# First slab of the output projection multiplied unsplit, and the sixth weight slab loaded behind the fifth

## The edit

Slab 0 is no longer split. Eight fp32 products take it as it landed, with the attention's rows in fp32: two ahead of the last doubling and one behind it, in place of the idle products, one behind the first product of the group norm, four behind the second. Its high and low halves, and those of the attention's rows, are no longer made. The first product of the wave's end and the one after it move to other PSUM banks in the second wave, since banks 4 and 5 now gather the output. Slab 5 no longer waits for slab 0 to be used, and is issued right behind slab 4.

```diff
@@ loads
         def slab(l):
             n = slab_size(l)
-            if l == RING:
-                sp.wait_ge(slab_used, 1)
             if l > RING:
                 sp.wait_ge(slab_used, l - RING + 1)
...
         sp.wait_ge(xt_ready, 2 * STEPS)
         slab(RAW + 1)
+        slab(RING)
...
-        for l in range(RING, L_FF + 6):
+        for l in range(RING + 1, L_FF + 6):
             slab(l)
@@ ScalarE
-            ac.activation(mix_hi[:, 0:CC, 0:OT], banks[:, 7, ...], ACT.Copy).then_inc(amix_hi, 1)
+            ac.activation(mix_at[:, :, 0:OT], banks[:, 7, ...], ACT.Copy).then_inc(amix_ready, 1)
...
-            if i in (STEPS - 2, STEPS - 1):
-                wait_landed(ac, 0)
-                ac.wait_ge(state_ready, 2)
-                for q in range(2):
-                    x = slice(SLAB // 4 * (2 * (i % 2) + q), SLAB // 4 * (2 * (i % 2) + q + 1))
-                    ins = ac.activation(slab_high_half(0)[:, x], slab_raw(0)[:, x], ACT.Copy)
-                ins.then_inc(slab_hi, 1)
@@ VectorE
-        first_low_half(0)
-        first_low_half(1)
         chain_s(NB - 2)
@@ TensorE
+        def whole_out(k, m):
+            at_cols = slice(k * D + m * AW, k * D + (m + 1) * AW)
+            return mm(banks[0:NC, 5 - m, :], mix_at[:, k, :], slab_raw(0)[:, at_cols], k == 0, False)
...
             if i == STEPS - 1:
-                pe.wait_ge(amix_lo, 1)
-                keep_clock(WARM_CHAIN + 2, cst[:, 0:128])
+                pe.wait_ge(amix_ready, 1)
+                pe.wait_ge(scr_ready, 4)
+                wait_landed(pe, 0)
+                whole_out(0, 0)
+                whole_out(0, 1)
         def beside_doubling(i):
             if i == STEPS - 1:
-                keep_clock(WARM_CHAIN, cst[:, 0:128])
+                whole_out(1, 0)
...
         mm(banks[:, 7, 0:CC * NC], const("centre"), yy...).then_inc(gnc_ps, 1)
-        slab_ready(0)
-        out_part(0, 0, mix_hi, slab_high_half, True, False)
+        whole_out(1, 1)
         pe.wait_ge(gn_sq, 1)
         mm(banks[:, 0, ...], const("heads"), gtmp).then_inc(gnv_ps, 1)
-        for m in range(2):
-            if m:
-                out_part(0, m, mix_hi, slab_high_half, True, False)
-            out_part(0, m, mix_hi, slab_low_half, False, False)
-            ins = out_part(0, m, mix_lo, slab_high_half, False, False)
-        ins.then_inc(slab_used, 1)
+        whole_out(2, 0)
+        whole_out(2, 1)
+        whole_out(3, 0)
+        whole_out(3, 1).then_inc(slab_used, 1)
```

More of the change, by code:

```diff
@@ L241, in layer @@
     with ExitStack() as low:
-        first_high = sb(low, "first_high", [P, SLAB], F32R)
-    with ExitStack() as low:
         last_low = sb(low, "last_low", [P, SLAB], F32R)
@@ L269, in layer @@
         low_up_hi = sb(early, "low_up_hi", [P, AW], F32R)
[L271 to L276, removed]
+    with ExitStack() as early:
+        sb(early, "before_slab", [P, 4 * CC * XC])
+        first_slab = sb(early, "first_slab", [P, SLAB])
     r2c = ExitStack()
@@ L300, in layer @@
     rqm = ExitStack()
-    mix_hi = sb(rqm, "mix_hi", [P, KT, NC], F32R)
-    mix_lo = sb(rqm, "mix_lo", [P, KT, NC], F32R)
+    mix_at = sb(rqm, "mix_at", [P, CC, NC])
+    mix_hi = sb(rqm, "mix_hi", [P, CC, NC], F32R)
+    mix_lo = sb(rqm, "mix_lo", [P, CC, NC], F32R)
     rqm.close()
@@ L343, in slab_low_half @@
     def slab_low_half(l):
-        return slab_place(l, first_low, slab_lows, late_low, last_low)
+        return slab_place(l, None, slab_lows, late_low, last_low)
     def slab_high_half(l):
-        return s_hi[:, (l - 1) % HIGH, :] if l else first_high[:, :]
+        return s_hi[:, (l - 1) % HIGH, :]
     def wait_landed(engine, l):
@@ L486, in layer @@
     a_pt = sem("a_pt")
-    amix_hi = sem("amix_hi")
     s_max = sem("s_max")
@@ L491, in layer @@
     s_prob = sem("s_prob")
-    smix_hi = sem("smix_hi")
     tok_ps = sem("tok_ps")
@@ L527, in layer @@
     a_scores = sem("a_scores")
+    amix_ready = sem("amix_ready")
+    smix_ready = sem("smix_ready")
     a_norm = sem("a_norm")
-    amix_lo = sem("amix_lo")
     s_score = sem("s_score")
@@ L534, in layer @@
     s_own = sem("s_own")
-    smix_lo = sem("smix_lo")
     at_ps = sem("at_ps")
@@ L578, in tok_bank, with u_bank, wt_bank @@
         return 4 + (i + 2 * (n % 2)) % 3
+    def u_bank(w):
+        return (5, 0)[w]
+    def wt_bank(w):
+        return (4, 1)[w]
     def spread_bank(c):
@@ L922, in att_mix @@
             ac.wait_ge(a_pv, H)
-            ac.activation(mix_hi[:, 0:CC, 0:OT], banks[:, 7, 0:CC * OT].rearrange("p (c t) -> p c t", c=CC), ACT.Copy)\
-                .then_inc(amix_hi, 1)
-            own(amix_hi)
+            ac.activation(mix_at[:, :, 0:OT], banks[:, 7, 0:CC * OT].rearrange("p (c t) -> p c t", c=CC), ACT.Copy)\
+                .then_inc(amix_ready, 1)
+            own(amix_ready)
         def sample_exp():
@@ L938, in sample_mix @@
             ac.wait_ge(s_sum, 1)
-            ac.activation(mix_hi[:, 0:CC, OT:NC], banks[:, 6, 0:CC].unsqueeze(2), ACT.Copy).then_inc(smix_hi, 1)
-            own(smix_hi)
+            ac.activation(mix_at[:, :, OT:NC], banks[:, 6, 0:CC].unsqueeze(2), ACT.Copy).then_inc(smix_ready, 1)
+            own(smix_ready)
         def tok_copies(n):
@@ L982, in wave_end @@
                 ac.wait_ge(s_ps, 2 * w)
-            ac.activation(nu[:, :], banks[:, 5, :], ACT.Copy, scale=-1.0).then_inc(nu_ready, 1)
+            ac.activation(nu[:, :], banks[:, u_bank(w), :], ACT.Copy, scale=-1.0).then_inc(nu_ready, 1)
             ac.wait_ge(nu_ready, 2 * w + 1)
             ac.wait_ge(wt_ps, w + 1)
-            ac.activation(wt[:, w, :], banks[:, 4, :], ACT.Copy).then_inc(wt_ready, 1)
+            ac.activation(wt[:, w, :], banks[:, wt_bank(w), :], ACT.Copy).then_inc(wt_ready, 1)
             own(wt_ready)
@@ L1314, in scale @@
             own(a_norm)
[L1316 to L1320, removed]
         def sample_score():
@@ L1344, in sample_heads @@
             own(s_own)
[L1346 to L1350, removed]
         def across(x):
@@ L1478, in own_scores @@
             own(scr_ready)
[L1480 to L1485, removed]
         def beside_halving(i):
@@ L1507, in beside_doubling @@
                 old_state(0)
-                sample_low()
             if i == 7:
@@ L1515, in beside_doubling @@
                 chain_s(1)
-                att_low()
                 link(tt(vown[:, :, :], vown[:, :, :], cols("gn_b").unsqueeze(2).broadcast_to([P, CC, NC]), ALU.add))
@@ L1553, in slab_low @@
             n = split_size(l)
-            ve.wait_ge(slab_hi, l + 2)
+            ve.wait_ge(slab_hi, l)
             tt(slab_low_half(l)[:, 0:n], slab_raw(l)[:, 0:n], slab_high_half(l)[:, 0:n].bitcast(F32), ALU.subtract)\
@@ L1563, in _ @@
         link(tt(yy[:, :, :], yy[:, :, :], vown[:, :, :], ALU.add))
-        ve.tensor_copy(mix_hi[:, CC:KT, :], yy[:, :, :]).then_inc(mixb_ready, 1)
+        ve.tensor_copy(mix_hi[:, :, :], yy[:, :, :]).then_inc(mixb_ready, 1)
         own(mixb_ready)
-        tt(mix_lo[:, CC:KT, :], yy[:, :, :], mix_hi[:, CC:KT, :].bitcast(F32), ALU.subtract).then_inc(mixb_ready, 1)
+        tt(mix_lo[:, :, :], yy[:, :, :], mix_hi[:, :, :].bitcast(F32), ALU.subtract).then_inc(mixb_ready, 1)
         slab_low(1)
@@ L2028, in chain_s @@
             if n == 0:
-                pe.wait_ge(smix_lo, 1)
+                pe.wait_ge(smix_ready, 1)
             if n == 2:
@@ L2057, in u_block @@
                 ins.then_inc(u0_ps, 1)
-            u_block(2 * w, 5)
+            u_block(2 * w, u_bank(w))
             pe.wait_ge(xt_ready, 2 * (NLEV - 1) * (w + 1))
@@ L2065, in wave_end @@
                 c, p, hs = head(h)
-                ins = mm(banks[p, 4, quarter(c)], kktok[:, hs], xf[:, 2 + g, quarter(i)])
+                ins = mm(banks[p, wt_bank(w), quarter(c)], kktok[:, hs], xf[:, 2 + g, quarter(i)])
             ins.then_inc(wt_ps, 1)
             if w:
-                pe.wait_ge(amix_lo, 1)
+                pe.wait_ge(amix_ready, 1)
                 chain_s(2 * w)
@@ L2176, in half_product @@
             return mm(out, hi[:, k, :], wl, False, last)
+        pe.wait_ge(wt_ready, NB // 2)
         for h in range(H):
@@ L2192, in _, with out_part @@
         chain_s(NB - 1)
-        def out_part(l, m, x, half, first, last):
+        def out_part(m, x, half, last):
             for k in range(CC):
                 at_cols = slice(k * D + m * AW, k * D + (m + 1) * AW)
-                ins = mm(banks[0:NC, 5 - m, :], x[:, CC * l + k, :], half(l)[:, at_cols], first and k == 0, last and k == CC - 1)
+                ins = mm(banks[0:NC, 5 - m, :], x[:, k, :], half(1)[:, at_cols], False, last and k == CC - 1)
             return ins
         def slab_ready(l):
-            pe.wait_ge(slab_hi, l + 2)
-            pe.wait_ge(slab_lo, l + 2)
+            pe.wait_ge(slab_hi, l)
+            pe.wait_ge(slab_lo, l)
         pe.wait_ge(y_ready, 1)
@@ L2207, in _ @@
```

(33 more changed lines are left out.)

## The computation

```python
proj = x_ext @ w_in                                   # q, k, v of attention; r, k, v, w, a, g of RWKV-7
att = dilated_window_attention(q, k_all, v_all, prefix)
rw = rw_cur + (rw_prev - rw_cur) * mu_shift
def step(S, inp):                                     # RWKV-7 state, delta rule
    sa = jnp.einsum('bhvk,bhk->bhv', S, -kk_t)
    S = S * w_t[:, :, None, :] + sa[..., None] * (kk_t * a_t)[:, :, None, :] + v_t[..., None] * k_t[:, :, None, :]
    return S, jnp.einsum('bhvk,bhk->bhv', S, r_t)
y = group_norm(y) * gn_w + gn_b                       # per head
y = (y + bonus) * g
mixed = jnp.concatenate([att, y], axis=-1)
h = mixed @ w_out                                     # 1024 x 1024
x1 = layer_norm(ALPHA * x + h, ln1_g, ln1_b)
hu = x1 @ w_ffn_in                                    # 1024 x 5632
f = (silu(conv(gate)) * up) @ w_ffn_out               # 2816 x 1024
y = layer_norm(ALPHA * x1 + f, ln2_g, ln2_b)
```

## The kernel as it stood

| | |
|---|---|
| time, median of 3 runs | 407.22 us (406.54 to 416.5) |
| the profiled execution's own time | 405.26 us |
| its span, slowest core | 402.6 us (cores 397.9 to 402.6) |
| TensorE matmul busy | 379.7 us, 94% |
| VectorE busy | 290.8 us, 72% |
| ScalarE busy | 200.7 us, 50% |
| mean granted TensorE clock of a core | 0.986 to 0.997 |
| HBM read | 60.46 MB |
| the chain that ended last | TensorE 71%, VectorE 11%, ScalarE 8%, DMA 7%, issue 2% |

### Its profile

How to read it: one execution, slowest core, us unless ns; L and a number is a source line. 1 busy time by engine, 2 the same in 40 slices (tenths; PEclk the granted TensorE clock), 3 DMA queues, 4 the chain that set the end, 5 groups by cost and what they waited for, 6 DMA issues and landing times.

```text
span 402.6 us, 9102 instructions; the slowest of 8 cores (397.9 to 402.6 us)
## 1 busy us (share of the span) xinstructions
PE 379.7 (94%) x3906; PEld 296.9 (74%) x3906; DVE 290.8 (72%) x480; ACT 200.7 (50%) x261; POOL 15.2 (4%) x13
## 2 busy tenths in 40 slices
PE   7899999999999998899999999899999999999993
PEld 2799999999999987677689778688545555556550
DVE  1666973798975263798656577857889998989934
ACT  3567554346355335433534421547457667586801
POOL 0000000000000311000000000000200000000400
PEclk9999999999999999999999999989999999999998
DMA  7764243352130051010000005997868999999400
GB/s 195 274 243 141 90 155 103 118 178 93 50 104 2 28 149 30 15 30 17 15 15 2 2 17 168 322 343 254 277 216 257 324 340 345 343 335 343 185 0 26
DMA packets 11140, 61.88 MB, mean 154 GB/s; under 512 B 2774, under 2 KB 3186, under 8 KB 8156
## 3 DMA queue, kind: packets, MB, share of 16 engines
q1 hardware_dynamic: 11100, 61.31, 45.7%
HBM read 60.46 MB, written 0.85 MB: 152 GB/s over the span
## 4 chain that ended last, share of the span: by engine, by line
PE 71%; DVE 11%; ACT 8%; DMA 7%; issue 2%; SPq 0%; ACTq 0%; DVEq 0%
PE banks L1669 67%; DMA raw<-in_late 3%; DMA x_raw<-in_x 3%; DVE slab_lows L1127 2%; ACT s_hi L1041 2%; ACT xx L961 2%; PE banks L1921 1%; DMA w_raw<-in_w 1%; DVE last_low L1127 1%; DVE late_low L1127 1%; PE banks L1976 1%; PE banks L1882 1%; ACT hu L1058 1%; DVE conv L1130 1%; DVE own_lo L1127 1%
## 5 line engine op out<-in xcount | busy, mean ns | idle before, releaser
L1669 PE MATMUL banks<-x_lo,w_hi 128*128 128x258 f32 x272 | 76.7, 284 | 1.6 <-DVE x_lo L1127 1.6
L1669 PE MATMUL banks<-x_hi,w_hi 128*128 128x258 f32 x272 | 76.4, 288 | 1.5 <-ACT x_hi L818 1.5
L1669 PE MATMUL banks<-x_hi,w_lo 128*128 128x258 f32 x272 | 76.5, 283 | 0.0
L1669 PEld LDWEIGHTS banks<-x_hi,w_hi 128*128 128x128 f32 x272 | 50.5, 189 | 4.1 <-issue 3.1
L1669 PEld LDWEIGHTS banks<-x_lo,w_hi 128*128 128x128 f32 x272 | 51.4, 189 | 2.5 <-DVE x_lo L1127 1.7
L1669 PEld LDWEIGHTS banks<-x_hi,w_lo 128*128 128x128 f32 x272 | 51.3, 189 | 0.0
L1127 DVE TENSOR_TENSOR slab_lows<-raw,s_hi 128x3072 fp32r<-128x3072 f32 (+1 forms) x11 | 41.1, 3742 | 2.1 <-ACT s_hi L1041 2.1
L1041 ACT ACTIVATE s_hi<-raw 128x3072 fp32r<-128x3072 f32 (+1 forms) x11 | 33.8, 3082 | 3.0 <-DMA raw<-in_late 2.8
L727 ACT ACTIVATE w_hi<-w_raw 128x1024 fp32r<-128x1024 f32 x17 | 18.0, 1061 | 32.9 <-DMA w_raw<-in_w 32.9
L1127 DVE TENSOR_TENSOR pp<-banks,cst 128x512 f32<-128x512 f32 x28 | 17.8, 685 | 15.6 <-PE banks L1669 15.4
L1127 DVE TENSOR_TENSOR w_lo<-w_raw,w_hi 128x1024 fp32r<-128x1024 f32 x17 | 20.8, 1225 | 11.5 <-ACT w_hi L727 11.1
(11 more groups left out here) (348 smaller groups left out, 767.5 us busy)
## 6 DMA issues: line engine op xcount, KB each, us to landing
raw<-in_late SPq DMA_DIRECT2D x11, 2048.0 KB, 13.5
w_raw<-in_w SPq DMA_DIRECT2D x17, 512.0 KB, 3.7
raw_late<-in_late SPq DMA_DIRECT2D x3, 2048.0 KB, 13.0
raw_last<-in_late SPq DMA_DIRECT2D x3, 2048.0 KB, 13.5
own_raw<-in_w_qr SPq DMA_DIRECT2D x3, 1024.0 KB, 6.0
x_raw<-in_x SPq DMA_DIRECT2D x4, 516.0 KB, 10.0
first_float<-in_late SPq DMA_DIRECT2D x1, 2048.0 KB, 10.9
abias<-in_abias SPq DMA_DIRECT2D x8, 132.0 KB
```

What stands on the lines that cost most here:

```text
L1669: return pe.matmul(out, l, r, start=start, stop=stop)
```

## Measured

Run time went up by 1.0%.

The changed kernel takes 410.11 us (median of 9 runs, 408.3 to 411.34) where the kernel before takes 406.8 us beside it: a ratio of 1.010, 95% interval 1.007 to 1.0129. It is about 1% slower, 3.3 us by the medians, and clear of noise. The profiled execution took 408.3 us, the least of the nine, with spans of 399.7 to 406.1 us. The cores spread more than before (397.9 to 402.6).

A forecast was written before the change was run, and what follows sets the result against it. TensorE was taken to bound the kernel where the change acts. Terms: +0.6 us in the chain, -0.1 for one unsplit product ahead of the variance instead of four split, -0.2 slack elsewhere: about 407.5 us, range 405.2 to 409.5.

The forecast's parts named there:

- no later load moves but with TensorE: Loads after the sixth slab: the seventh is still issued at 290.75, so later loads shift only as TensorE does.
- nothing to give but quieter transfers: Sixth slab issued about 16 us earlier: its only gain is quieter transfers around 290 us, perhaps 0.2 us.
- The term for the earlier load: Sixth slab moved forward: perhaps 0.2 us saved by quieter transfers around 290 us.
- The strongest way to slower: Serial chain to y: full DMA engines, lower clock, unsplit products take twice their time; about 410 us; over 2% slower: 0.02.
- 0.6 us on the chain to the output y: End of the inverse: unsplit products replace idle ones, 1.31 to about 1.8 us and 0.77 to 0.9; 0.6 us more.
- The four behind the group norm: Four unsplit products (3.5 us) replace twenty split (some 4.6 us), hidden under VectorE's 4.42 us; saving becomes a longer wait.
- Copies and subtractions of the first slab: ScalarE's copy ran beside TensorE, VectorE's subtraction ended before TensorE needed the state; removing them is off the path.
- the luck of the clock: Two slowest cores, around 260 us: longer products hold the clock, 405.5 us; or it falls in the chain, about 410.

## Afterwards

### Why the prediction was wrong

The forecast was 407.5 us, hardly any change; the changed kernel takes 410.11 us against 406.8, 1.0% more.

**The main cause.** The sixth weight slab, 2 MB, is loaded right behind the fifth, some 16 us earlier, and is still on its way when the small loads of the first layer norm (residual rows, norm parameters, convolution state: about 1 MB together) are issued. The 16 DMA engines are full up to 284 us, on the slow cores up to 289 (share 0.94 to 0.97), so the last load that the norm's first sum waits for lands 9.3 to 12.1 us after its issue, where it took 4.9 to 6.1 before. Before, it had landed 2.8 to 4.0 us ahead of the sum; now the sum waits for it on every core, 0.5 to 3.4 us beyond what TensorE makes it wait. The stretch from the idle products ahead of the norm to the first FFN product grows from 4.94 us to 5.2 to 8.2. With the sixth slab alone put back to its old place, and all else of the change kept, the kernel took 406.5 us beside 405.88, a ratio of 1.002, and the stretch was 4.94 us on all cores again. With half of that slab early it took 407.2 us (1.0035), and the sum no longer waited for its loads.

**Which load the sum waited for.** It is the convolution state, 22 KB issued last, which the sum doesn't read. `ve.wait_ge(xo_landed, 32)` counts it together with the residual rows. On core 2 the rows landed at 289.1 us, 0.2 us behind the time at which TensorE's part was ready (an estimate: 1.25 us behind the start of the last group of products, as before), and the state at 291.9. By the landing times of rows and norm parameters the norm would have waited 1.0 to 1.5 us on three cores and not at all on five, had the state had a semaphore of its own. This is an estimate; no run tried it.

**The step that failed.** The prediction said of the earlier load that "no later load moves but with TensorE" and that it had "nothing to give but quieter transfers". It looked at the issue times of the slabs, and the seventh slab did keep its place. It left out the small loads between them: their issue times stayed, and their landing moved by 4 to 8 us. The rows to read were those of the issue-to-landing times of small loads (3.2 to 4.8 us for the residual rows before, 4.9 to 6.1 for the last one) beside the time at which the norm needs them (on the slowest core 10.2 us after the issue of the residual rows, 8.9 after that of the last one, so 3.9 us of slack), and what would be queued ahead: a slab of 2 MB at the some 325 GB/s of this stretch is an estimated 6.5 us more, 2.6 over the slack. The term for the earlier load, set at perhaps -0.2 us, was worth about +3 (1.010 less 1.002 of 406.8 us is 3.3).

**The clock.** TensorE fills its wait for the layer norm with four idle products, whose result nobody reads. On four cores the longer wait left it idle for 1.5 to 3.4 us behind them, and the granted clock then fell to 1.2 GHz around 296 to 299 us (0.50 to 0.67 in that window); the first six products of the FFN took 2.7 to 2.8 us in place of 1.56. From the first FFN product to the first transpose of the gate these cores took 12.8 to 14.0 us, the others 12.1: the lower clock cost them 0.7 to 1.9 us there. They are the four slowest cores, one of them (core 4) also because its end of the inverse began 2.3 to 4.4 us later than on the others. With seven idle products in place of four the clock stayed at 1.00 on all cores, the loads were nearly as late (7.8 to 11.8 us), and the kernel took 407.62 us (1.0059 in place of 1.010). So about 0.4 of the 1.0% is the clock, an estimate, as the two intervals overlap a little and the longer filler itself held the norm up on six cores. The Trainium skill, "TensorE: Matmul & The Clock Gate", Part 1, says that the throttled state is the default and that activity releases it; this trace agrees, with 2.80 us behind an idle stretch of 3.00 us and 1.56 us where idle products filled it.

**The strongest way to slower.** The prediction named full DMA engines and the lower clock, with about 410 us. The figure came out, but by luck: it put the loss in the chain to y, where the clock stayed at 1.00 on the slowest core, and not in the wait of the layer norm. Full engines and the lower clock were both there, at another place. That longer products in the chain suffer at the lower clock did show once: with the slab put back, two of them took 3.50 us on one core in place of 1.93.

**The unsplit products.** The prediction put 0.6 us on the chain to the output y for products of 512 columns in the place of idle ones. This term held. Two of them take 1.86 us in the place of five idle ones (1.31), one 0.91 in the place of three (0.77), and the chain to y is 0.7 us longer (0.6 was forecast). The four behind the group norm, said to hide under VectorE's low half of the second slab, do so: TensorE waits 0.86 us for it in place of 0.38, and nothing is gained. Copies and subtractions of the first slab that fell away were off the path, as said: from the product that centres y to the idle products ahead of the layer norm it is 12.5 us, where it was 12.6.

**The range.** It ended at 409.5 us, 0.6 under the result. It held the chain's term and the luck of the clock, and nothing for a wait that did not exist before.

### What to carry to other kernels

When a large load is moved forward, look at the small loads issued while it is still in flight: take their landing time, add the bytes now ahead of them at the rate of the stretch, and compare with when their reader needs them. Issued from another engine, they showed no clear gain (408.25 us here, its interval overlapping the changed kernel's); with half as much sent ahead of them they were in time. Look also at which of them the reader's semaphore counts: here it counted one that the reader doesn't read. Real work put in the place of an idle product that stands in a chain adds what it takes longer than the filler (0.7 us here), and filler sized for the old wait (3.6 us here) may be too short when the wait grows.

Two things were not tried: a sixth slab issued right behind the small loads, without waiting for the first slab to be used, and a semaphore of its own for the convolution state.

### What the runs showed of the hardware

- A load of 22 KB issued behind full DMA engines landed after up to 12.1 us, issued by ScalarE on a queue other than the slab's (7.6 to 12.1 us) as well as behind the slab in SyncE's queue (9.3 to 12.1). The Trainium skill, "DMA: Bandwidth & Descriptors", section "Queues, rings and completion order", says that each DMA engine goes round between its queues packet by packet. By that one would expect the loads on a queue of their own to land clearly ahead of the slab's rest; on core 1 of the run with the loads on ScalarE's queue the residual rows `xo` were issued at 277.59 and landed at 286.6, the slab at 285.7. The packet records of that run show the turns only late: the first packet of the small loads' queue starts 2.3 to 4.0 us after the issue of `xo`, with 0.1 to 0.95 MB of the slab still to come behind it.
- In the changed kernel the clock fell on core 4 after 1.52 us of idleness and did not on cores 3, 5 and 6 after 1.47, 1.59 and 1.42 us. With the small loads issued from ScalarE it fell after 1.84 and 1.95 us and did not after 1.60 and 1.78. The length of the last gap alone does not decide it; what else does stays open.
